# A fused two-block transformer layer: x_k's units placed in the last slots of the forgetting attention, mem's norm amid its first unit, and four weight slabs held for tile-order halves

### Which function is being tuned?

```python
def second_block(x, mem, ...):
    h = rmsnorm(x, ln1);  z = h @ w_in                       # ml_*, fx_q, fx_k, fx_v, fx_f
    ml_out = ...                                             # mLSTM, 4 heads
    fx_out = forgetting_attention(fq, fk, fv, log_sigmoid(fx_f + b))   # 8 heads of 64
    x = x + concatenate([ml_out, fx_out], -1) @ w_out
    x = x + cross_attention(rmsnorm(x, ln_x), rmsnorm(mem, ln_mem), w_xq, w_xkv, w_xo)   # 256 mem tokens, 4 heads
    u = relu(rmsnorm(x, ln2) @ w_ff1);  x = x + (u * u) @ w_ff2
    return rmsnorm(x, ln_f)

def forgetting_attention(q, k, v, lf):                       # S = 1024, dh = 64
    c = cumsum(lf)
    s = q @ k.T * dh ** -0.5 + (c[:, None] - c[None, :])     # causal
    return softmax(s) @ v

def cross_attention(h, memn, w_q, w_kv, w_o):
    k, v = split(memn @ w_kv, 2)                             # x_k and x_v below
    return (softmax((h @ w_q) @ k.T / 16) @ v) @ w_o
```

### What was edited?

- Order of units: x_k's eight units stand ahead of w_out's. They are computed from mem's normed rows, brought back from DRAM into the hi and lo activations, at the end of steps 25 to 31 and after the last values.
- The projection halves start one piece sooner, stand behind the fourth turn of a step and no longer around it; their evacuations (`fx_high`, `fx_low_parts`) move from steps 0 and 2 of a head to 1 and 3.
- Mem's norm goes between the first and the second projection half.
- The two transfers of the inverse sums are apart, with weight loads between them; in the last heads weights are issued ahead of them.
- w_o, w_out and w_xo hold four slabs for their second half, which runs in tile order; w_out's did not do so before. The tiles of the norm behind w_out (`lnx`) are turned during that half and the first half of x_v.

```diff
-    ("w_out", 2, (1024,) * 4),
-    ("x_k", 2, (1024,) * 4),
+    ("x_k", 1, (1024,) * 8),
+    ("w_out", 1, (1024,) * 8),
...
+FX_FILL = 25
-FX_T_AT = {3: 0, 0: 4, 2: 0, 1: 4}
+FX_T_AT = {3: 0, 0: 4, 2: 0, 1: 3}
...
 # SyncE
+                sp.wait_ge(mem_moved, 32)
+                for h in range(6):
+                    next_load(n0 + 4 + h)
+                    copies(2 * h + 3)
+                    if h:
+                        inverse_in(h - 1)
+                    copies(2 * h + 4)
+                    if h == 5:
+                        sp.wait_ge(fx["half"], HEADS)
+                        sp.dma_start(mem_hi_a.bitcast(F32), memh_d.rearrange("p (a b) c -> p a (b c)", b=2)).then_inc(mem_moved, 16)
+                        sp.dma_start(mem_lo_a.bitcast(F32), meml_d.rearrange("p (a b) c -> p a (b c)", b=2)).then_inc(mem_moved, 16)
+                    inverse_out(h)
+                next_load(n0 + 10)
+                copies(15)
+                inverse_in(5)
+                next_load(n0 + 11)
+                next_load(n0 + 12)
+                inverse_out(6)
+                next_load(n0 + 13)
+                next_load(n0 + 14)
+                inverse_in(6)
+                next_load(n0 + 15)
+                next_load(n0 + 16)
+                inverse_out(7)
+                next_load(n0 + 17)
+                inverse_in(7)
...
 # TensorE
+            def fx_fill(piece):
+                if piece <= FX_FILL:
+                    fx_half(3 + piece // 2, 7, 12 * (piece % 2), 12 * (piece % 2) + 12)
+                else:
+                    q = piece - FX_FILL - 1
+                    n = FIRST["x_k"] + q
+                    pe.wait_ge(w_lo_ready, n + 1)
+                    if q == 0:
+                        pe.wait_ge(fx["q_lo"], 4 * HEADS)
+                        pe.wait_ge(mem_moved, 64)
+                    else:
+                        pe.wait_ge(xa["k"], q)
+                    for x in range(24):
+                        k = x // 3
+                        w, v = ((w_hi, mem_hi_a), (w_hi, mem_lo_a), (w_lo, mem_hi_a))[x % 3]
+                        last = nc.tensor.matmul(ps[:, 7, 0:256], w[:, n % 2, k * P:(k + 1) * P],
+                                                v[:, k // 2, (k % 2) * 256:(k % 2) * 256 + 256], start=(x == 0), stop=(x == 23))
+                    last.then_inc(unit_done, 1)
...
             fx_half(0, 0, 0, 24)
+            mem_tile(0)
+            mem_tile(1)
             fx_half(1, 1, 0, 24)
-            norm("lnmem", mem_t_[1], 2, (2, 3), lambda o: pe.wait_ge(sw["fx_v"], 2 * o + 6))
...
             fx_scores(0, 0)
+            fx_fill(0)
...
-                    if m < 2 * HEADS:
-                        fx_half(m, 7, f0, f0 + 6)
                     if j >= 3:
                         fx_turn(h, s, (3,))
-                    if m < 2 * HEADS:
-                        fx_half(m, 7, f0 + 6, f0 + 12)
+                    fx_fill(4 * h + s + 1)
             fx_values(7, 3)
+            fx_fill(4 * HEADS + 1)
...
-            sweep("w_out", "mix", A_hi, A_lo, META, sw["w_out"], free=fx_read)
+            sweep_half("w_out", "mix", A_hi, A_lo, META, range(ST), fx_read)
...
+            sweep_tiles(FIRST["w_out"] + 4, wout_hi, wout_lo, A_hi, A_lo, META, lambda o: pe.wait_ge(sw["w_out"], TILES[o] + 1),
+                        lambda o: lnx_tile(o - 3) if o >= 3 else None)
...
 # ScalarE and VectorE, in the loop over steps (ScalarE is shown)
-                    m = 2 * h + 2 + s // 2
-                    if s in (0, 2) and 3 <= m < 2 * HEADS:
-                        fx_high(m)
+                    if k % 2 and 3 + k // 2 < 2 * HEADS:
+                        fx_high(3 + k // 2)
+                    if k > FX_FILL:
+                        x_key(k - FX_FILL - 1)
```

More of the change, by code:

```diff
@@ L287, in block_kernel @@
         fx_qb, fx_kb = ar("fx_qb", 16384, [P, 2, S], F32R), ar("fx_kb", 24576, [P, 2, S], F32R)
[L288 to L296, removed]
+        fx_th, fx_tl = ar("fx_th", 32768, [P, 5, HB], F32R), ar("fx_tl", 43008, [P, 5, HB], F32R)
+        fx_p = ar("fx_p", 53248, [P, 2816])
+        fx_vs = ar("fx_vs", 64512, [P, 2, ST, P], F32R)
+        fx_o = ar("fx_o", 72704, [P, S])
+        fx_low = ar("fx_low", 76800, [P, 2, 256])
+        fx_ident, fx_future = ar("fx_ident", 78848, [P, P], F32R), ar("fx_future", 79360, [P, P], F32R)
+        fx_inv = ar("fx_inv", 79872, [P, S])
+        x_kT = ar("x_kT", 88064, [P, KT, 256])
         x_v = ar("x_v", 8192, [P, 2, D])
@@ L408, in copies, with inverse_out @@
                         sp.dma_start(fx_kb[64:66, e, :].bitcast(F32), nc_d[u]).then_inc(landed, 16)
-                def inverse(h):
-                    rows = slice(64 * (h % 2), 64 * (h % 2) + 64)
+                def inverse_out(h):
                     sp.wait_ge(fx["inv"], h + 1)
@@ L414, in inverse, with inverse_in @@
                                  allow_slow_non_contiguous=True).then_inc(fx["inv_out"], 16)
+                def inverse_in(h):
+                    rows = slice(64 * (h % 2), 64 * (h % 2) + 64)
                     sp.wait_ge(fx["inv_out"], 16 * (h + 1))
@@ L419, in inverse, with next_load @@
                                  .to_broadcast([64, S])).then_inc(fx["inv_in"], 16)
-                for n in range(n0, n0 + 3):
+                def next_load(n):
                     sp.wait_ge(w_lo_ready, n - 1)
                     load(n, n % 2, 1024)
+                for n in range(n0, n0 + 4):
+                    next_load(n)
                 sp.wait_ge(fx["ones"], 1)
@@ L430, in fx_loads @@
                 copies(2)
[L431 to L435, removed]
-                        if m < 2 * HEADS:
-                            copies(m)
-                    inverse(h)
-                sp.wait_ge(fx["o"], 4 * HEADS)
-                sp.wait_ge(mem_moved, 32)
-                sp.dma_start(mem_hi[:, :, :].bitcast(F32), memh_d).then_inc(mem_moved, 16)
-                sp.dma_start(mem_lo[:, :, :].bitcast(F32), meml_d).then_inc(mem_moved, 16)
+                sp.wait_ge(mem_moved, 32)
+                for h in range(6):
[23 more added lines that the diff above has]
+                inverse_in(7)
+                sp.wait_ge(fx["out"], HEADS)
+                sp.wait_ge(mem_moved, 64)
+                sp.dma_start(mem_hi_x[:, :, :].bitcast(F32), memh_d).then_inc(mem_moved, 16)
+                sp.dma_start(mem_lo_x[:, :, :].bitcast(F32), meml_d).then_inc(mem_moved, 16)
             for name, iterations, widths in SEGMENTS:
@@ L447, in _ @@
                     fx_loads()
+                elif name == "x_k":
+                    continue
                 elif name == "w_out":
-                    for n in range(n0 + 3, n0 + 8):
+                    for n in range(n0 + 2, n0 + 8):
                         sp.wait_ge(w_lo_ready, n - 1)
@@ L487, in lows, with low_held @@
                     low(b - 1, 0)
-            def low_held(n, e_hi, e_lo):
-                for u in range(2):
+            def low_held(n, e_hi, e_lo, count):
+                for u in range(count):
                     pool.wait_ge(w_hi_ready, n + u + 1)
@@ L501, in _ @@
             lows(0, a)
-            low_held(a, wo_hi, wo_lo)
-            lows(a + 2, a + 4)
+            low_held(a, wo_hi, wo_lo, 4)
+            low(a + 4, 0)
+            low(a + 5, 1)
             for o in range(1, ST - 1):
                 new_x(o)
-            low(a + 4, 0)
             new_x(ST - 1)
@@ L530, in _ @@
             low(n0 + 2, n0 % 2)
-            for h in range(HEADS):
+            for h in range(7):
+                low(n0 + h + 3, (n0 + h + 3) % 2)
                 if h >= 1:
[L533 to L536, removed]
                     value_low(h + 1)
-            normalised(7)
-            lows(n0 + 10, b)
-            low_held(b, wxo_hi, wxo_lo)
+                    normalised(h - 1, n0 + h + 4)
+            for n in range(n0 + 10, n0 + 18):
+                low(n, n % 2)
+            normalised(6, n0 + 18)
+            normalised(7, n0 + 18)
+            e = FIRST["w_out"] + 4
+            for n in range(n0 + 18, e):
+                low(n, n % 2)
+            low_held(e, wout_hi, wout_lo, 4)
+            lows(e + 4, b)
+            low_held(b, wxo_hi, wxo_lo, 4)
             c = UNITS - 4
-            lows(b + 2, c)
-            low_held(c, wff_hi, wff_lo)
+            lows(b + 4, c)
+            low_held(c, wff_hi, wff_lo, 2)
             for n in range(c + 2, UNITS):
@@ L642, in sweep_unit, with sweep_tiles @@
                 last.then_inc(unit_done, 1)
-            def sweep_tiles(n, e_hi, e_lo, hi, lo, off, free, then=None):
-                held = ((e_hi, e_lo, 0), (e_hi, e_lo, 1), (w_hi, w_lo, n % 2), (w_hi, w_lo, (n + 1) % 2))
+            def sweep_tiles(n, e_hi, e_lo, hi, lo, off, free, then=None, two=False):
+                held = [(e_hi, e_lo, kp) for kp in range(4)]
+                if two:
+                    held[2:] = [(w_hi, w_lo, n % 2), (w_hi, w_lo, (n + 1) % 2)]
```

(152 more changed lines are left out.)

73 lines of the change are left out of this document (30 added, 43 removed).

### What does the profiler show before the change?

One profiled execution on the slowest core, in us unless ns is written; L12 is line 12 of the kernel. 1 busy time (PEld: TensorE's weight loads), 2 busy tenths in 40 slices (PEclk: granted clock), 3 DMA queues, 4 the chain that ended last, 5 costly groups with the idle time before them and its releaser, 6 DMA issues.

```text
span 2901.9 us, 34459 instructions
## 1 busy us (share of the span) xinstructions
PE 2781.6 (96%) x13636; PEld 2283.7 (79%) x13636; DVE 1031.3 (36%) x1292; ACT 922.9 (32%) x1469; POOL 581.4 (20%) x246
## 2 busy tenths in 40 slices
PE   7999999999999999999998998999999999999999
PEld 6677788898888887777676776877687888888887
DVE  3444423653322223734424664222324213022123
ACT  4455531112222124433434554243423212121122
POOL 1000012211222222321111222251012222222221
PEclk9899999999999999999999998999999999999999
DMA  3000001111111113221111213230011111111112
GB/s 122 13 13 13 14 22 51 45 51 37 44 49 50 48 47 127 87 68 37 44 37 56 52 42 114 82 116 29 22 51 39 49 51 49 46 52 51 44 51 87
DMA packets 49918, 152.54 MB, mean 53 GB/s; under 512 B 13108, under 2 KB 13364, under 8 KB 49032
## 3 DMA queue, kind: packets, MB, share of 16 engines
q1 hardware_dynamic: 44848, 126.01, 13.9%
q10 hardware_dynamic: 4952, 24.82, 2.2%
HBM read 135.95 MB, written 10.67 MB: 51 GB/s over the span
## 4 chain that ended last, share of the span: by engine, by line
PE 83%; issue 6%; DVE 5%; ACT 3%; POOL 2%; DMA 1%; ACTq 0%; POOLq 0%; DVEq 0%; SPq 0%
PE ps L557 45%; PE ps L638 16%; PE ps L760 3%; PE ps L657 3%; PE ps L1069 2%; PE ps L731 2%; PE ps L1027 1%; POOL w_lo L475 1%; PE ps L749 1%; PE ps L1208 1%; PE ps L1021 1%; PE ps L616 1%; DVE fx_tl L2475 1%; PE ps L1127 1%; PE ps L1106 1%
## 5 line engine op out<-in xcount | busy, mean ns | idle before, releaser
L475 POOL TENSOR_TENSOR w_lo<-w_raw,w_hi 128x1024 fp32r<-128x1024 f32 x213 | 521.2, 2447 | 2028.0 <-ACT w_hi L1308 2028.0
L557 PE MATMUL ps<-A_hi,w_hi 128*128 128x512 f32 (+1 forms) x1920 | 550.0, 373 | 6.8 <-DVE mla_tmp L2146 1.5
L557 PE MATMUL ps<-A_lo,w_hi 128*128 128x512 f32 (+1 forms) x1920 | 545.3, 370 | 0.0
L557 PE MATMUL ps<-A_hi,w_lo 128*128 128x512 f32 (+1 forms) x1920 | 544.8, 370 | 0.0
L1308 ACT ACTIVATE w_hi<-w_raw 128x1024 fp32r<-128x1024 f32 x213 | 224.6, 1055 | 556.9 <-PE ps L638 382.8
L557 PEld LDWEIGHTS ps<-A_hi,w_hi 128*128 128x128 f32 x1920 | 342.2, 189 | 71.1 <-issue 7.7
L557 PEld LDWEIGHTS ps<-A_lo,w_hi 128*128 128x128 f32 x1920 | 343.7, 189 | 61.7
L557 PEld LDWEIGHTS ps<-A_hi,w_lo 128*128 128x128 f32 x1920 | 343.3, 188 | 61.6
L2538 DVE TENSOR_TENSOR X<-ps,X 128x512 f32<-128x512 f32 x96 | 66.4, 691 | 391.9 <-PE ps L638 338.1
L638 PE MATMUL ps<-w_lo,U_hi 128*128 128x512 f32 x448 | 174.3, 389 | 0.0
L638 PE MATMUL ps<-w_hi,U_lo 128*128 128x512 f32 x448 | 174.3, 389 | 0.0
(11 more groups left out here) (424 smaller groups left out, 4067.6 us busy)
## 6 DMA issues: line engine op xcount, KB each, us to landing
w_raw<-in_units SPq DMA_DIRECT2D x203, 512.0 KB, 3.5
X<-in_x ACTq DMA_DIRECT2D x4, 1024.0 KB, 12.3
X<-in_x ACTq DMA_DIRECT2D x1, 4096.0 KB, 15.2
x_spill<-X ACTq DMA_DIRECT2D x1, 4096.0 KB, 12.2
X<-x_spill ACTq DMA_DIRECT2D x1, 4096.0 KB, 14.0
out<-lnf_xn SPq DMA_DIRECT2D x8, 512.0 KB, 2.6
w_raw<-in_units SPq DMA_DIRECT2D x12, 256.0 KB, 2.6
negm_bc<-negm_rows ACTq DMA_DIRECT2D x4, 512.0 KB, 3.6
```

The lines of the kernel that those rows point to most:

```text
L475: nc.gpsimd.tensor_tensor(w_lo[:, slot, :], w_raw[:, slot, :], w_hi[:, slot, :].bitcast(F32), ALU.subtract).then_inc(w_lo_ready, 1)
L557: last = nc.tensor.matmul(out, w[:, slot, o:o + m], v[:, k, cols] if k is not None else v[:, cols], start=(first and j == 0 and q == 0), s ...
```

### How long did it take before?

| | |
|---|---|
| median of 3 runs | 2900.01 us (2898.79 to 2902.25) |
| profiled execution, its time | 2903.7 us |
| its span | 2901.9 us |
| TensorE matmul busy | 2781.6 us, 96% |
| weight loads on TensorE | 2283.7 us, 79% |
| VectorE, ScalarE, GpSimd busy | 1031.3, 922.9, 581.4 us |
| chain that ended last | PE 83%, issue 6%, DVE 5%, ACT 3%, POOL 2% |
| read from HBM, written | 135.95 MB, 10.67 MB |

### Faster or slower?

Faster: a run takes 1.1% less time than it did.

The kernel takes 2867.08 us, median of 4 runs (2866.0 to 2872.43), where the kernel before takes 2899.96 us (2898.79 to 2902.25, 4 runs). The ratio is 0.9889 with a 95% interval of 0.9872 to 0.9906: 33 us or 1.1% faster.

The account below looks back on a forecast made before the run. TensorE was taken as the bound, losing time to waits and a low clock. Gains of 20 (x_k), 5 (splits), 3 (mem's norm, extra piece) and 2 us (slabs) sum to 30: 2870 us, range 2859 to 2884.

Parts of the forecast that it names:

- x_k in the bare last steps: End of attention to x_heads, 191 us before: x_k fills six bare steps, leaving 168 us; 20 us gained after 3 off.
- the wait in w_out: At w_out: it may wait for the last inverse, whose transfers now queue behind weights; 3 us taken off the gain.
- Splits in the light steps: In the heads: q/k splits move into light odd steps; of 8.3 us of waits for fx_kb perhaps 5 go.
- The second half of the reason: In the heads: matmuls no longer surround the fourth turn; shares the 5 us forecast for fx_kb waits.
- Mem's norm and an extra first piece of filler: Ahead of head 0: both should fill about 3 us of waiting.
- Slabs held in fours: At the norms' leads: weight slabs held in fours gain 2 us.
- The slower side: Last steps: softmax chain, x_k's waits and ScalarE work add all of x_k, light steps stall; about 2910 us; slower 0.03.

### Why was the prediction right in its total, and wrong in the sizes of its terms?

The forecast was 2870 us in a range of 2859 to 2884, the time is 2867.1: 33 us faster, forecast were 30. The main cause of the measured outcome is that TensorE waits less inside the forgetting attention. Heads went from 28.8 to 26.85 us (12.6 us in all), because VectorE's splits of q and k moved to steps with less work on VectorE. The start of the attention went from 33.8 to 24.2 us (9.5), because mem's norm moved between two projection halves. About 8 us more are gone in the stretches in which slabs are now held in fours. Moving x_k, which was to bring 20 of the 30 us, brought 2.

- **x_k in the bare last steps, 20 us: missed.** The forecast gave the last six steps with x_k 49 us, w_out 92 and x_v 27, and 3 more for a wait in w_out: 171 where the kernel before takes 191.6. Measured were 46.4, 112.9 and 30.2, that is 189.5. The steps came out 2.6 us shorter than forecast, and their granted clock is 1.00 in a window after where one window before has 0.56. The term that failed is the wait in w_out, sized at 3 us: TensorE waits 17.4 us for the third unit's low part, and has a granted clock of 0.50 in the window behind it. The forecast feared the last inverse sums, whose transfers queue behind weights. In fact the load of that unit now stands in SyncE's program behind the wait for the last attention product and behind mem's 2 MB reload, beside X's 4 MB; it took 17.3 us to land instead of 3.8. Before the change it had been issued ahead of the last head's inverse sums. With mem's reload moved behind w_out's loads, and nothing else, the kernel took 2850.3 us and the same stretch 171.8 us, of which w_out took 95.1. That is a gain of 19.8 over the kernel before: the 20 us are there, and one load's place in line gave them back. They belong to the new order of the whole stretch, as x_k was not tried alone.
- **Splits in the light steps, 5 us: too small.** The heads gave 12.6 us. All waits for the split `fx_kb` went, 10.0 us in the kernel before counted from the first head on (8.3 from 1600 us), not half of them. With the filler matmuls one step later and the splits in the heavy steps again the head was 28.55 us, the waits were 8.0 us, and the kernel took 2886.3 us. The second half of the reason, that matmuls no longer surround the fourth turn of a step, brought nothing: with six of them put back ahead of it the head stays at 26.85 us, though the kernel took 2873.0 us, 6 more, of which 5.3 lie in unchanged code ahead of w_o in the profiled execution.
- **Mem's norm and an extra first piece of filler, 3 us: too small.** The stretch from the first projection half to the first turn lost 9.5 us. The kernel before had three waits there, 3.7, 2.4 and (for the first turn) 3.6 us, and a granted clock of 0.51 from 1540 to 1550 us; 3 us cover neither all the waits nor the clock. With the norm back behind the second half the stretch took 36.1 us, 11.9 more, of which 7.2 us were waits, and the kernel 2885.4 us. The extra piece does fill about 3 us of waiting, as forecast: the wait for the first turn is 0.78 us with it and 3.86 without. The stretch is 24.2 us either way, and the gain shows in the last steps, which hold one x_k unit fewer.
- **Slabs held in fours, 2 us: too small.** x_heads to the end lost 4.2 us. Two held slabs in w_xo bring back waits of 1.4 and 1.7 us and 3.7 us of that stretch. The kernel with two held slabs took 2876.8 us, 9.7 more, and 6 of these are not explained. The 3.9 us from w_o to the first half fit the same reason in part (a wait of 1.8 us for a low part is gone there), but that was not tried alone.
- **The slower side, 2910 us, in which x_k lengthens the last steps by all of its own time: did not come.** Neither mem's first reload nor low parts held up x_k's units for more than one wait of 2.4 us, and the last steps with seven x_k units in them took 5.5 us more than they had bare.

So the range held the time by luck, because misses of opposite sign met: 18 us too much for x_k's place, about 20 too little for the other three.

### What carries over to other kernels?

When work is put into an idle stretch, follow the in-order issue queue behind it: every load that was issued ahead of a slow wait must still be, and a bulk reload that nobody needs for 90 us belongs behind the small loads that are needed next. A wait on TensorE can cost more than its length: 7.2 us of waits for mem's norm cost 11.9 us, with a granted clock of 0.50 in the window of the second wait. So a forecast has to price the stretch by its granted clock and not by the waits alone. Where an engine is far from full on average, look at the single steps: VectorE is busy 36% of the span, and moving 1.4 us of its work per projection half from a heavy to a light step went with heads that are 1.7 to 1.95 us shorter.

### What did the runs show of the hardware?

- A 512 KB load that shared the DMA engines with 2 MB and 4 MB reloads took 17.3 us to land, and 18.0 us in the kernel where it was the next unit's turn, against a median of 3.8 us; in the first case the engines moved 441 GB/s. Beside the 4 MB reload alone such a load took 9.2 us.
- The stretch of unchanged code ahead of w_o was 1082.6 to 1083.6 us long in five profiled executions and 1087.8 to 1088.6 us in three, in kernels that are the same there. In the first 120 us of before and after the granted clock differs (0.83 against 1.00 from 100 to 120 us). The 14 later times of the kernel before lie between 2894.5 and 2904.0 us, so a difference of 5 us between two medians of 4 runs may be this alone.
